# The end of a mixture-of-experts block: combining matmuls placed ahead of a branch, and the second row of each pair added by a DMA

### What does this kernel compute?

```python
h_res = h_res + mix
...
    y = y + jnp.einsum('nef,efd->nd', hid, w_down[gi])      # two experts per token are nonzero
h_res = h_res + hier_moe(...)
return rmsnorm(h_res, g_final)
```

### Which lines change?

The combining matmuls become a function; TensorE issues it right after its last fixed block and waits, ahead of the test for further blocks, and issues it again inside the test's branch where there are further blocks (VectorE then waits for the second set). The tests are nested, so that with `more` at 0 one test is made in place of two. SyncE reads back the first rows of the pairs alone, 4 transfers; when one has landed, GpSimd issues a DMA that reads the second rows from DRAM and adds them to the tile in SBUF. VectorE then adds the tile to the residual, and its order of work at the end is another.

```diff
-def further_blocks(eng, more, block):
+def further_blocks(eng, more, block, at_end=None):
     first = NBASE // 2
     with eng.If(more > 0):
         block(first, 1)
-    with eng.If(more > 1):
-        block(first + 1, 0)
-        with eng.Fori(first + 1, first + (NFUR + 1) // 2) as t:
...
+        with eng.If(more > 1):
+            block(first + 1, 0)
+            with eng.Fori(first + 1, first + (NFUR + 1) // 2) as t:
...
+        if at_end:
+            at_end()
...
             for j in range(NT):
-                for c in range(2):
-                    sp.dma_start(y_pairs[:, j, c, :], pair_tiles[:, j, c, :]).then_inc(y_in[j][c], 16)
+                sp.dma_start(y_sums[:, j, :], pair_tiles[:, j, 0, :]).then_inc(y_in[j][0], 16)
...
             for j in range(NT):
                 pool.wait_ge(y_in[j][0], 16)
-                pool.tensor_tensor(y_pairs[:, j, 0, :], y_pairs[:, j, 0, :], x_sb[:, j, :], ALU.add).then_inc(half_summed, 1)
+                pool.dma_start(y_sums[:, j, :], pair_tiles[:, j, 1, :], accum_op=ALU.add).then_inc(y_in[j][1], 16)
...
-            further_blocks(dve, more, lambda t, p: expert(t, p, False, True))
+            further_blocks(dve, more, lambda t, p: expert(t, p, False, True), lambda: dve.wait_ge(combined, 2 * NT))
...
             def add_scattered(j):
-                dve.wait_ge(half_summed, j + 1)
                 dve.wait_ge(y_in[j][1], 16)
-                dve.tensor_tensor(x_sb[:, j, :], y_pairs[:, j, 0, :], y_pairs[:, j, 1, :], ALU.add).then_inc(summed, 1)
+                dve.tensor_tensor(x_sb[:, j, :], x_sb[:, j, :], y_sums[:, j, :], ALU.add).then_inc(summed, 1)
...
             add_scattered(0)
             add_scattered(1)
+            add_scattered(2)
             add_last(0)
-            add_scattered(2)
-            add_last(1)
             add_scattered(3)
-            add_last(2)
-            last_norm(0)
-            add_last(3)
             for j in range(1, NT):
+                add_last(j)
+            for j in range(NT):
                 last_norm(j)
...
-            further_blocks(pe, more, expert_further)
+            def combine():
+                for j in range(NT):
+                    for n in range(2):
+                        rows = slice(n * CAP, (n + 1) * CAP)
+                        ins = pe.matmul(ps[:, 2 * j + n, :], last_rows[rows, j * P:(j + 1) * P], y_last[rows, :],
+                                        start=True, stop=True)
+                    ins.then_inc(combined, 1)
+
             pe.wait_ge(y_lo, NBASE)
             pe.wait_ge(y_hi, NBASE)
             pe.wait_ge(last_known, 2)
-            for j in range(NT):
-                for n in range(2):
...
-                ins.then_inc(combined, 1)
+            combine()
+            further_blocks(pe, more, expert_further, combine)
```

More of the change, by code:

```diff
@@ L137, in further_blocks @@
         block(first, 1)
-    with eng.If(more > 1):
-        block(first + 1, 0)
-        with eng.Fori(first + 1, first + (NFUR + 1) // 2) as t:
[L141 to L144, removed]
+        with eng.If(more > 1):
+            block(first + 1, 0)
+            with eng.Fori(first + 1, first + (NFUR + 1) // 2) as t:
+                with eng.If(2 * t + (1 - NBASE) < more):
+                    block(t, 1)
+                with eng.If(2 * t + (2 - NBASE) < more):
+                    block(t + 1, 0)
+        if at_end:
+            at_end()
 def encoder_block(nc, a, out):
@@ L206, in encoder_block @@
         x_part = region(80 * KB + 4 * NK * SLICES * P, 128 * KB)("x_part", [NT - 1, D])
-        y_pairs = region(32 * KB, 64 * KB)("y_pairs", [NT, 2, D])
+        y_sums = region(32 * KB, 48 * KB)("y_sums", [NT, D])
         keep = region(128 * KB, end)
@@ L410, in encoder_block @@
         whole = sem("whole")
-        half_summed = sem("half_summed")
         summed = sem("summed")
@@ L736, in last_rstd @@
                 rsqrt(stat[:, 56 + j:57 + j], stat[:, 52 + j:53 + j]).then_inc(l_rstd, 1)
+            pair_tiles = scratch_y.rearrange("(j p c) d -> p j c d", p=P, c=2)
             for j in range(NT):
                 pool.wait_ge(y_in[j][0], 16)
-                pool.tensor_tensor(y_pairs[:, j, 0, :], y_pairs[:, j, 0, :], x_sb[:, j, :], ALU.add).then_inc(half_summed, 1)
+                pool.dma_start(y_sums[:, j, :], pair_tiles[:, j, 1, :], accum_op=ALU.add).then_inc(y_in[j][1], 16)
             for j in range(NT):
@@ L1754, in _ @@
             pe.wait_ge(last_known, 2)
-            for j in range(NT):
-                for n in range(2):
-                    rows = slice(n * CAP, (n + 1) * CAP)
-                    ins = pe.matmul(ps[:, 2 * j + n, :], last_rows[rows, j * P:(j + 1) * P], y_last[rows, :],
-                                    start=True, stop=True)
-                ins.then_inc(combined, 1)
+            combine()
+            further_blocks(pe, more, expert_further, combine)
 _INS = ["x", "w_in", "w_out", "g_mix", "lam_params", "subln_g", "hgrn_gnorm_g", "hgrn_lb", "g_ffn",
```

### What did one profiled run look like?

How to read it: one execution, slowest core, us unless ns; L and a number is a source line. 1 busy time by engine, 2 the same in 40 slices (tenths; PEclk the granted TensorE clock), 3 DMA queues, 4 the chain that set the end, 5 groups by cost and what they waited for, 6 DMA issues and landing times.

```text
span 1025.6 us, 11693 instructions
## 1 busy us (share of the span) xinstructions
PE 887.8 (87%) x3913; PEld 450.7 (44%) x3913; DVE 466.2 (45%) x675; ACT 235.8 (23%) x505; POOL 216.8 (21%) x243
## 2 busy tenths in 40 slices
PE   5998999899988996999968888988888898877783
PEld 3444566457545663576653333333333333332331
DVE  1654698569955996498681111011111111111115
ACT  4124322532253224322211111011111111110112
POOL 1012433234231433163201111110111111011015
PEclk9999999999999998999979999899999999899996
DMA  9922020203020005400889999999999999999975
GB/s 290 360 62 59 3 81 1 82 0 82 0 82 0 0 0 170 164 1 1 335 363 382 426 425 428 424 427 428 425 428 427 427 427 427 426 429 427 428 313 198
DMA packets 69729, 252.72 MB, mean 246 GB/s; under 512 B 14368, under 2 KB 47392, under 8 KB 55872
## 3 DMA queue, kind: packets, MB, share of 16 engines
q1 hardware_dynamic: 64256, 242.17, 58.8%
q0 software_dynamic: 4864, 8.01, 2.1%
q10 hardware_dynamic: 576, 2.10, 0.5%
HBM read 244.26 MB, written 16.78 MB: 255 GB/s over the span
## 4 chain that ended last, share of the span: by engine, by line
PE 57%; DVE 15%; DMA 12%; ACT 6%; issue 6%; SPq 2%; POOL 0%; DVEq 0%; ACTq 0%; POOLq 0%
PE ps L1692 18%; DMA ring<-in_w_up 11%; PE ps L1438 10%; PE ps L1715 9%; PE ps L1447 4%; PE ps L1573 4%; DVE sg L793 4%; PE ps L1531 2%; DVE hid L1139 2%; PE ps L1703 2%; DVE square L813 2%; DVE picked L839 1%; ACT sl L1371 1%; ACT probs L1253 1%; PE ps L1486 1%
## 5 line engine op out<-in xcount | busy, mean ns | idle before, releaser
L1438 PE MATMUL ps<-w_sb,hT 128*128 128x512 f32 x512 | 231.0, 598 | 3.8 <-DMA w_sb<-in_w_in 3.0
L1692 PE MATMUL ps<-ring,xT 128*64 128x512 f32 x704 | 155.2, 593 | 8.9 <-DMA ring<-in_w_up 7.6
L1438 PEld LDWEIGHTS ps<-w_sb,hT 128*128 128x128 f32 x512 | 95.6, 191 | 116.3 <-issue 106.4
L1139 DVE SCALAR_TENSOR_TENSOR hid<-ps,wslot,sl 64x512 f32<-64x512 f32 x33 | 25.0, 756 | 224.8 <-ACT sl L1371 224.7
L704 POOL DMA_INDIRECT pair_rows<-ysb,idx_s x32 | 29.4, 919 | 387.7 <-DVE ysb L1148 387.7
L1692 PEld LDWEIGHTS ps<-ring,xT 128*64 128x64 f32 x704 | 54.6, 137 | 106.6 <-issue 105.2
L660 POOL TENSOR_TENSOR ke<-decay,turned 128x896 f32<-128x896 f32 x32 | 69.4, 2169 | 150.6 <-ACT decay L1275 150.5
L1715 PE MATMUL ps<-ring,hidT 128*64 128x512 f32 x352 | 85.2, 627 | 11.9 <-ACT hidT L1375 11.9
L1148 DVE COPY ysb<-ps 64x512 f32<-64x512 f32 x32 | 22.2, 692 | 157.9 <-PE ps L1715 157.9
L1692 PE MATMUL ps<-extra_gate,xT 128*64 128x512 f32 x176 | 77.4, 592 | 4.0 <-DMA extra_rest<-in_w_up 4.0
L1692 PE MATMUL ps<-extra_rest,xT 128*64 128x512 f32 x176 | 77.5, 593 | 0.0
(11 more groups left out here) (228 smaller groups left out, 1109.8 us busy)
## 6 DMA issues: line engine op xcount, KB each, us to landing
ring<-in_w_down SPq DMA_DIRECT2D x22, 2048.0 KB, 27.5
ring<-in_w_gate SPq DMA_DIRECT2D x18, 2048.0 KB, 26.1
ring<-in_w_up SPq DMA_DIRECT2D x18, 2048.0 KB, 31.0
extra_rest<-in_w_down SPq DMA_DIRECT2D x10, 2048.0 KB, 25.8
w_sb<-in_w_in SPq DMA_DIRECT2D x64, 256.0 KB, 4.6
extra_gate<-in_w_gate SPq DMA_DIRECT2D x8, 2048.0 KB, 24.7
extra_rest<-in_w_up SPq DMA_DIRECT2D x8, 2048.0 KB, 29.3
ring<-in_w_gate SPq DMA_DIRECT2D x8, 1024.0 KB, 9.5
```

The lines of the kernel that those rows point to most:

```text
L1139: dve.scalar_tensor_tensor(hid[p][CAP:P, :], ps[CAP:P, 2 + p, :], wslot[CAP:P, p, :], sl[p][CAP:P, :], ALU.mult, ALU.mult).then_inc(hid_do ...
L1438: ins = pe.matmul(ps[:, j % 2, :], hT[:, k, j * P:(j + 1) * P], w_sb[:, (2 * k + n) * 512:(2 * k + n + 1) * 512], start=k == 0, stop=k == ...
L1692: ins = pe.matmul(ps[n * CAP:(n + 1) * CAP, 2 + p, :], xT[:, k, p * CAP:(p + 1) * CAP], tensor[:, at + k * F:at + (k + 1) * F], start=k == ...
```

### What were the times without the change?

| | |
|---|---|
| median of 3 runs | 1024.5 us (1024.0 to 1024.6) |
| profiled execution, its own time | 1027.48 us |
| span of its trace | 1025.6 us |
| mean granted TensorE clock | 0.962 |
| PE busy (TensorE matmul) | 887.8 us, 87% |
| DVE busy (VectorE) | 466.2 us, 45% |
| ACT busy (ScalarE) | 235.8 us, 23% |
| POOL busy (GpSimd) | 216.8 us, 21% |
| chain of work that ended last: PE / DVE / DMA | 57% / 15% / 12% |

### What did the forecast say?

VectorE's 9.7 us of work after the last adding DMA's landing at 1011 was taken to set the end: 1020.7 instead of 1022.6 us, 1.9 us less. Forecast 1022.3 us, range 1019.2 to 1026.5.

### What happened to the run time?

The edit hardly moved the run time (+0.44%).

| | before | after |
|---|---|---|
| median | 1024.54 us (1023.75 to 1025.64, 8 runs) | 1028.74 us (1027.93 to 1029.78, 8 runs) |
| ratio to before | | 1.0044, 95% interval 1.0035 to 1.0054 |
| profiled execution, its own time | 1027.48 us | 1029.37 us |
| span of its trace | 1025.6 us | 1027.5 us |

The account below looks back on a forecast made before the run.

Parts of the forecast that it names:

- What the matmuls' move removes: TensorE after its last block: most of 3.12 us without issue goes; combining matmuls start at about 1004.2 us.
- What bounds the end before: Kernel's end before the change: from the first combined tile VectorE's adds and scalings limit, to 1022.6; last store 3.0 us later.
- When the last adding DMA lands: GpSimd's four adding DMAs: 2 MB at 1.5 to 2 times plain time, last landing 1009 to 1012, estimate 1011 us.
- What follows the landing: VectorE between last landing and last store: four adds of 1.13 and four scalings of 1.29 us, 9.7 us.
- The case of free DMAs: At the end, were adding DMAs free: first combined tile limits, 1006.3 + 10.8 = 1017.1 us, 5.5 us less.
- The other side: Adding DMAs at a third of plain rate or over 2 us per issue: landing 1016, time near 1027.5; slower 0.22.

### Why was the prediction wrong?

The main cause of the 4.2 us: the four DMAs that add 2 MB into SBUF fill the 16 DMA engines and move only 201 GB/s, against 386 for the same four transfers without the addition, so VectorE waits for the sums. With the addition left out (the second rows then overwrite the first) the kernel took 1024.3 us (ratio to before 1.0004, interval 0.9990 to 1.0017), with it 1028.7 (1.0044). With the adding DMAs and VectorE's new order alone, the matmuls left in their old place, it took 1028.9 us (1.0040, interval 1.0025 to 1.0055). With adding DMAs of half the bytes it took 1024.8 us (1.0004).

- **What the matmuls' move removes: right.** I forecast that the matmuls which spread the last block over the tokens would start about 3 us earlier. They started 3.0 us earlier, measured from the last block's first matmul (as all such times below). They also ran in 3.70 us instead of 6.29: the granted clock was 0.59 of full speed there before, after 3.8 us in which TensorE did nothing, and 1.00 after, when it had paused for 0.8 us.
- **What bounds the end before: half right.** I said that from the first combined tile on VectorE is the limit. It is, but its time isn't free of GpSimd's sums. With the matmuls' move made alone the kernel took 1024.3 us (ratio 1.0001, interval 0.9988 to 1.0013). In its trace VectorE came to its third add of the read-back 2.1 us earlier than before; that add then ran beside GpSimd's last sum and took 3.36 us, against 2.03 before and 1.2 for the three that began ahead of a sum or beside none, and the part from the last block on was only 0.7 us shorter. On this the Trainium skill, SBUF — State Buffer, section Who interferes with whom, states that a VectorE instruction with two SBUF inputs contends with a GpSimd instruction that reads SBUF. The 3.36, 2.03 and 1.2 us agree with it.
- **When the last adding DMA lands: wrong, and this is the step that failed.** I put it at 1009 to 1012, by my estimate 1011 us of the trace before, which is 21.2 us after the last block's first matmul. It landed 25.4 us after that matmul (at 1013.5 in the trace after), 4.2 us later than I said. The time for each byte was inside what I allowed (1.5 to 2 times as long; measured 1.9 against plain transfers from the same queue). The prediction writes down neither a start for the adding nor a plain rate, so how the 4.2 us divide between the two can't be read from it. What the runs show is this. At 201 GB/s the 2.1 MB take 10.4 us, so a landing at 21.2 needs the adding to have the 16 engines to itself from 10.8 us on. But the plain rows of tile 3 were in only by 14.2 us (1002.4 in the trace after). The two kinds of transfer shared the engines until then: from 998 to 1002.4 us the plain ones took 70% of the engines' time and the adding ones 33%, for 0.23 MB. The 1.9 MB then left are another 9.3 us at 201 GB/s, which gives 23.5; with the 9.7 us that I put behind it the last scaling would end at 33.2, against 32.8 before, and there is no gain. The landing came 1.9 us later still: from 1011.0 to 1013.6 us the adding DMAs kept the engines only 31% busy.
- **What follows the landing: sized slightly low.** I forecast 9.7 us from the last add of the read-back to the last scaling; it took 10.7 (1013.53 to 1024.27). VectorE waited 0.44 and 0.72 us before the last two scalings for the reciprocal roots, whose GpSimd instructions took 1.00, 1.47 and 1.28 us beside VectorE's scalings instead of 0.2 and 0.55. The 0.72 us stands before the last scaling in the trace before too, and the forecast put it at nothing. With all adds ahead of all scalings these roots have less time to hide in; no run varied the order alone.
- **The case of free DMAs: too hopeful where it can be checked.** I gave 5.5 us less for DMAs that cost nothing, which no run has. Without the addition the last of the second rows landed at 19.4 us, and by my sum that is 3.7 us less. In the trace the last scaling ends 1.6 us earlier than before (31.2 against 32.8): VectorE came to the landed rows 1.1 us late, as it is busy for 9.4 of the 10.0 us from its first add on, and the part behind took the 1.0 us more. To the end of the span it is 1.3 us (34.5 against 35.8). The timed runs show no gain (from 1.0 us less to 1.7 us more). Why they don't show the 1.3 us isn't settled; it is only 0.3 us beyond their interval.
- **The other side: the right mechanism, the wrong conditions.** My strongest way to a slower kernel was a landing at 1016 us of the trace before, 26.2 us after the matmul, by a third of the plain rate or 2 us for an issue. Half the rate was enough for 25.4, with 0.87 us for an issue.

The two terms together explain the sum in the traces. (The forecast of 1022.3 us itself lies 0.3 us below what 1.9 us less than 1024.5 gives.) The prediction had the last scaling end 1.9 us earlier than before; 4.2 us of later landing and 1.0 us behind it make it 3.3 us later (36.1 against 32.8 us from the last block's first matmul). The timed runs have 4.2.

### What carries over to other kernels?

A DMA that adds is not a free adder: price it by the bytes and by the time in which all DMA engines are full, and count most of its bytes from where the plain transfers ahead of it end. Here it took four sums off GpSimd and left VectorE as many as before, but what had no room was the DMA: before the change the last of 4.2 MB of plain rows was in at 1010.2 us, while the combining matmuls ran to 1013.4; afterwards half of these bytes went at about half the rate. Before moving the producer of one input earlier, look when the other inputs of the same operation come: the 3 us by which TensorE started earlier were worth nothing while VectorE waited for the read-back.

### What did the runs show that I had not expected?

- Adding transfers of float32 from DRAM into SBUF: 201 GB/s at full engines in 4 KB packets, 181 in 2 KB packets, against 386 for plain ones from the same queue. The Trainium skill, DMA: Bandwidth & Descriptors, section SDMA does more than copy, states that each DMA engine has small compute units inline with the data, one of which adds two streams element by element. That the second stream costs as much engine time as the first agrees with the 1.9 times, but it isn't shown by a run of its own.
- TensorE's granted clock fell inside the last block in some traces and not in others, after the same pause of 0.47 us: with the matmuls' move alone its down product took 5.35 us at a clock of 0.69, and with the addition left out also 5.35 us at 0.69; with both parts of the change it took 3.65 us at 1.00. The two levels, 1.2 and 2.4 GHz, show as 6.29 and 3.70 us of the same 16 combining matmuls, the slow one partly at each. With the adding DMAs alone they ran at 1.00 after a pause of 2.73 us, before the change at 0.59 after one of 3.83. What decides it in the last block isn't shown by these runs.
